# Issuing the lower gate and up chunk ahead of the read-back of the turned hidden rows

**Profile.** The page is one execution under the profiler, slowest core; times in us unless marked ns, Lnnn a source line. Parts: engine busy times, 40 slices in busy tenths (PEclk is TensorE's granted clock), DMA queues, the critical chain, the costliest instruction groups (busy, mean ns, idle before and its releaser), DMA issues.

```text
span 1081.9 us, 14282 instructions
## 1 busy us (share of the span) xinstructions
PE 1072.1 (99%) x5197; PEld 882.7 (82%) x5197; DVE 772.0 (71%) x779; ACT 579.4 (54%) x641; POOL 137.3 (13%) x137
## 2 busy tenths in 40 slices
PE   8999999999999999999999999999999999999997
PEld 6888888888888788888888888888878887888886
DVE  5756557799979775555679665677999787655566
ACT  5755654768554544444456655547774546344441
POOL 1498000000000000000006970000000000000000
PEclk9999999999999999999999999999999999999999
DMA  8877879355566486777737877775455674688761
GB/s 285 263 216 231 296 223 225 105 184 171 175 185 208 149 272 226 233 259 225 250 124 231 248 244 254 230 199 165 148 166 157 195 268 133 209 268 270 235 208 40
DMA packets 192371, 226.39 MB, mean 209 GB/s; under 512 B 31540, under 2 KB 157128, under 8 KB 192328
## 3 DMA queue, kind: packets, MB, share of 16 engines
q1 hardware_dynamic: 192328, 225.83, 65.5%
HBM read 214.26 MB, written 11.53 MB: 209 GB/s over the span
## 4 chain that ended last, share of the span: by engine, by line
PE 97%; DMA 1%; SPq 1%; DVE 1%; issue 0%; ACT 0%; DVEq 0%
PE ps L578 25%; PE ps L555 19%; PE ps L557 18%; PE ps L556 18%; PE ps L538 4%; PE ps L540 2%; PE ps L974 1%; PE ps L976 1%; PE ps L975 1%; PE ps L593 1%; DMA raw<-in_ffn_w_up 1%; PE ps L901 1%; DMA tp<-in_ln_b 0%; PE ps L686 0%; PE ps L685 0%; PE ps L684 0%
## 5 line engine op out<-in xcount | busy, mean ns | idle before, releaser
L1449 DVE TENSOR_TENSOR w_lo<-raw,w_hi 128x2048 fp32r<-128x2048 f32 x172 | 399.9, 2329 | 166.7 <-ACT w_hi L1058 165.6
L1058 ACT CAST w_hi<-raw 128x2048 fp32r<-128x2048 f32 x172 | 328.1, 1910 | 162.1 <-PE ps L578 78.9
L555 PE MATMUL ps<-w_hi,xT 128*128 128x512 f32 x848 | 331.8, 391 | 0.3 <-DVE w_lo L1461 0.2
L556 PE MATMUL ps<-w_lo,xT 128*128 128x512 f32 x848 | 330.1, 389 | 0.0
L557 PE MATMUL ps<-w_hi,xT 128*128 128x512 f32 x848 | 330.1, 389 | 0.0
L555 PEld LDWEIGHTS ps<-w_hi,xT 128*128 128x128 f32 x848 | 159.2, 188 | 36.2 <-issue 2.5
L557 PEld LDWEIGHTS ps<-w_hi,xT 128*128 128x128 f32 x848 | 159.2, 188 | 33.0
L556 PEld LDWEIGHTS ps<-w_lo,xT 128*128 128x128 f32 x848 | 159.2, 188 | 32.7
L578 PE MATMUL ps<-w_hi,rows_hi 128*128 128x512 f32 x396 | 126.6, 393 | 0.0
L578 PE MATMUL ps<-w_hi,rows_lo 128*128 128x512 f32 x396 | 125.4, 390 | 0.0
L578 PE MATMUL ps<-w_lo,rows_hi 128*128 128x512 f32 x396 | 125.2, 389 | 0.0
(11 more groups left out here) (248 smaller groups left out, 1117.1 us busy)
## 6 DMA issues: line engine op xcount, KB each, us to landing
raw<-in_ffn_w_down SPq DMA_DIRECT2D x44, 1024.0 KB, 6.6
raw<-in_ffn_w_gate SPq DMA_DIRECT2D x86, 512.0 KB, 4.1
raw<-in_ffn_w_up SPq DMA_DIRECT2D x86, 512.0 KB, 5.2
raw<-in_w_in SPq DMA_DIRECT2D x30, 1024.0 KB, 5.1
hid_dram<-qT SPq DMA_DIRECT2D x160, 64.0 KB, 2.8
qT<-hid_dram SPq DMA_DIRECT2D x40, 256.0 KB, 2.6
raw<-in_w_out SPq DMA_DIRECT2D x8, 1024.0 KB, 4.9
raw<-in_w_in SPq DMA_DIRECT2D x8, 512.0 KB, 5.0
```

The lines of the kernel that those rows point to most:

```text
L555: mm(o, xT[:, c, 0, tok], h, start=c == UPPER_FIRST[0], stop=False, skip_group_check=True)
L556: mm(o, xT[:, c, 0, tok], w, start=False, stop=False, skip_group_check=True)
L1058: nc.scalar.copy(w_hi[s][:, :], raw[s][:, :]).then_inc(hi_made.sem, 1)
L1449: tt(w_lo[s][:, :], raw[s][:, :], f32(w_hi[s][:, :]), ALU.subtract).then_inc(lo_made.sem, 1)
```

**Timings so far.**

| what | value |
|---|---|
| time, median of three runs | 1084.87 us |
| the profiled execution | 1083.67 us, span 1081.9 us |
| TensorE (PE) busy | 1072.1 us, 99% of the span |
| VectorE (DVE) busy | 772.0 us, 71% |
| ScalarE (ACT) busy | 579.4 us, 54% |
| chain of waits that ended last | 97% TensorE |
| all waits of TensorE on other engines that the profile lists | 2.9 us, in 4 places, all in the first 30 us |
| DMA queue of the kernel | 225.83 MB, 65.5% of the 16 engines' span |
| ScalarE idle until a read-back landed | 96.9 us, 38 times |

**Reference program.**

```python
def swiglu(x, w_gate, w_up, w_down):
    return (jax.nn.silu(x @ w_gate) * (x @ w_up)) @ w_down      # 1024 -> 2816 -> 1024

for l in range(DEPTH):                                          # DEPTH = 2, x is 256 x 1024
    x = layer_norm(ALPHA * x + 0.5 * swiglu(x, ffn1_w_gate[l], ffn1_w_up[l], ffn1_w_down[l]), ln1_g[l], ln1_b[l])
    mix = hybrid_mixer(x, ...)
    x = layer_norm(ALPHA * x + mix, ln2_g[l], ln2_b[l])
    x = layer_norm(ALPHA * x + 0.5 * swiglu(x, ffn2_w_gate[l], ffn2_w_up[l], ffn2_w_down[l]), ln3_g[l], ln3_b[l])
```

**Change tried.** The helper that sent the blocks out, waited for them and read them back is cut in two. In the loops over the steps, SyncE now issues the blocks' way out, then the lower gate and up chunk (which waits for its slot), and only then waits for the blocks and issues the read-back. The upper chunk in front and the down chunk behind keep their places. Behind the last step of a net the two halves follow each other as before.

```diff
-            def turn_hidden(l, n):
+            def blocks_to_dram(l, n):
 
                 sp.wait_ge(blocks_made.sem, blocks_made.at(l, n))
                 for a in range(4):
                     sp.dma_start(hid_dram.rearrange("g i a r -> a i g r")[a],
                                  hid_blocks[32 * a:32 * a + 32, :].rearrange("i (g r) -> i g r", g=4)
                                  ).then_inc(blocks_out.sem, 16)
+
+            def hidden_back(l, n):
+
                 sp.wait_ge(blocks_out.sem, blocks_out.at(l, n))
                 sp.dma_start(hid_turned, hid_dram.rearrange("g i a r -> (g i) (a r)")).then_inc(h_turned.sem, 16)
...
                 def step(i):
 
                     load(l, k0 + i * 3 - 1, gate_up(w_gate, w_up, l, 1, i * 256), 2)
-                    turn_hidden(l, f * (STEPS - 1) + i - 1)
+                    blocks_to_dram(l, f * (STEPS - 1) + i - 1)
                     load(l, k0 + i * 3, gate_up(w_gate, w_up, l, 0, i * 256), 0)
+                    hidden_back(l, f * (STEPS - 1) + i - 1)
                     load(l, k0 + i * 3 + 1, rows(w_down, l, i * 256 - 256), 1)
...
                 load(l, k0 + FFN_CHUNKS - 1, rows(w_down, l, DFF - 256))
-                turn_hidden(l, (f + 1) * (STEPS - 1))
+                blocks_to_dram(l, (f + 1) * (STEPS - 1))
+                hidden_back(l, (f + 1) * (STEPS - 1))
```

**After the run.** Run time went up by 0.89%.

The change makes the kernel slower: 1094.22 us (median of six runs, 1092.7 to 1094.79) against 1084.74 us (median of six, 1083.54 to 1086.6), a ratio of 1.0089 with a 95% interval of 1.0079 to 1.01. The profiled execution took 1094.1 us, its span is 1092.3 us.

What follows compares the result with a forecast made beforehand. The prediction took TensorE, fed without a gap in the four FFN nets, as the bound. Four waits of about 1.6 us add 6.4 us to 1084.9, giving 1091.3; it predicted 1091 us, range 1086.5 to 1096.

Steps and rivals of the forecast that it cites:

- nothing could be gained: Four FFN nets: TensorE busy 99% of the span, so gate and up earlier by 2 to 4 us is worth nothing.
- the read-back queues behind the chunk: Net's first step: read-back, behind 1 MB gate and up in the same queue, lands at 382.9 instead of about 380.4.
- The rival: Sixteen DMA engines serve read-back beside chunk, lateness under the 0.9 us slack, time stays 1085 us; within 0.2%: chance 0.19.
- The size of one wait: First step of each net: delay 2.5 us against slack 0.9 us, so TensorE waits about 1.6 us.
- the sum: Whole kernel: 1084.9 us plus 6.4 us for one wait in each of four nets, 1091.3 us.
- the settled steps are free: Settled steps: rows_lo has 5.9 us of slack, so a delay of some 3 us vanishes there.
- the second steps: Second steps of the nets, still catching up, may add a few microseconds to the 1091.3 us.

**Why the prediction was right, and where it was too small.**

**The main cause.** The read-back of the hidden rows (256 KB) was issued behind a 1 MB chunk, and in the second net's first step it landed 5.2 us after its issue instead of 2.6 us. In the first step of each of the four FFN nets `rows_lo`, which is made from it, had been ready only 0.7 to 0.9 us before TensorE took it. With the read-back late, TensorE waited in each, and lost 2.47, 2.04, 1.92 and 1.88 us. That is 8.3 us of the 10.4 us between the two profiled executions; the medians lie 9.5 us apart (1084.7 and 1094.2 us). With the new order in these four steps alone the kernel already lost 8.1 us (ratio 1.0079, 1.0059 to 1.01).

**That nothing could be gained** held. The prediction argued that TensorE is fed without a gap, so that gate and up landing earlier shorten nothing. They went out earlier by 1.5 us in the second net's first step and by 1.0 us in a settled one (a step well into a net, where the transfers have caught up), less than the 2 to 4 us it named, and no time came back: with the new order kept outside the first and the middle steps (i = 2 and 5 to 7) of each net, the time was that of before, ratio 1.0001 (0.9991 to 1.001).

**That the read-back queues behind the chunk** held, and it was the bytes, not the issue. With the gate half alone ahead, the read-back went out at the same moment as in the full change (3.61 us after VectorE began the split that frees the slot, in both), `rows_lo` was late by 1.16 us instead of 2.81, and the kernel took 1086.6 us against 1083.7. The rival, that the sixteen DMA engines serve the read-back beside the chunk, fell twice: on the same queue by this, and with the read-back on ScalarE's own queue by the packets. From 1.6 to 3.2 us behind its issue 614 packets of SyncE's queue moved and none of its own, while with nothing ahead its packets had started 0.8 us behind the issue.

The Trainium skill, in "DMA: Bandwidth & Descriptors", section "Queues, rings and completion order", has each DMA engine take turns between the queues that have work, and change over only when it has drained a whole packet of one queue, typically 9 to 17 descriptors and at most 64. With packets of the typical size the read-back on its own queue should have had a turn well before the chunk was through. Here it did not, and the measurement decides: 988 pieces of about 1 KB, some 62 for each of the 16 engines, moved while 3 of the read-back's did. The upper limit of 64 is not contradicted by that. The same page's section "Issuing engines are not separate DMA queues" has transfers end up on the same 16 engines and interleave there, whoever issues them. The 5.2 us from either queue agree with the first half of it; that packets of both queues move in one stretch was seen only once the chunk was almost through.

**The size of one wait** was the step that was mis-sized. I had estimated that the read-back lands 0.5 us behind the up half, which made `rows_lo` 2.5 us late and the wait 1.6 us. Measured in the second net, it was 2.81 us late: it was issued 0.2 us later than I took it to be, and landed 5.2 us after that instead of 5.0. The slack there was 0.93 us, which leaves 1.88 us; the rest of the 2.04 us is in the start itself, 0.15 us between the end of `rows_lo` and the first product. Four waits of 1.6 us made 6.4; four as measured make 8.3.

**What the sum left out** is the clock. Behind the longest wait, in the first net, TensorE's granted clock over 4 us was 0.57 and the next down products were 1.7 us later for it. This is in the profiled execution of the full change; with only the four first steps changed, the profiled execution had its clock at 1.00 behind all four waits. How much of the median is due to it the runs do not settle. Of the six runs of the full change three have a mean granted clock of 0.997 and a median of 1094.34 us, the other three 0.999 and 1093.5 us.

**That the settled steps are free** held in the full change: in a settled step of the first net `rows_lo` still ended 3.6 us ahead of its use, down from 5.9. But the prediction took the second steps for the only other place that might cost something. With the four first steps put back, 3.1 us stayed (ratio 1.0035, 1.0023 to 1.0047): in the third net the two steps behind the second layer's parameter loads (i = 5 and 6), which had 1.4 and 1.9 us of slack before, now made TensorE wait 1.9 us. In the full change this place cost nothing, most likely because TensorE had already waited in the first step of that net and the transfers had caught up. The total came near the forecast partly by luck: the waits were larger than forecast, and this second place did not add to them.

**What to carry to other kernels.**

Before a small transfer that something waits for is put behind a large one, take its new landing as the end of the large one, and compare the lateness with the slack of the tightest step, not of the settled one: here the tight ones were the first of a loop and those next to extra loads. An engine that never waits can't be helped by earlier data, only hurt by later data. When several places are tight, the first wait can hide the next ones, so undoing a change where it shows may uncover another place; and where one wait is named, see whether putting back just those steps returns the whole time.

**What the runs showed of the hardware.**

- A 256 KB transfer on ScalarE's queue did not overtake 1 MB issued on SyncE's queue 0.5 to 1 us before it: 3 of its packets moved while 988 of SyncE's did, and the other 141 in the 1.8 us behind. Which part of the DMA path holds them in that order was not tried.
- Waits of TensorE in otherwise dense work could cost clock. In the full change the loss of 2.47 us was followed by 4 us at a mean granted clock of 0.57, at a price of 1.7 us, and those of 1.9 to 2.04 us were not followed by any. With the read-back on ScalarE's queue losses of 2.01, 2.13 and 3.90 us were followed by 4 us at 0.61, 0.67 and 0.57, and one of 2.04 us was not. So at a loss of about 2 us both outcomes were seen.
